# Two transformer blocks on one core: the first stage spreads the conditioning vector and sums the squares on TensorE, and takes the modulations of K-tile 1 earlier

### What does this kernel compute?

```
mods = silu(c) @ w_ada + b_ada            # c: 1024 values, w_ada: 1024 x 9216
sh1, sc1, gt1, ... = mods in nine parts of 1024
h = rmsnorm(x, g_pre) * (1 + sc1) + sh1   # rmsnorm: x / sqrt(mean(x*x) + 1e-6) * g
x = x + 0.5 * gt1 * rmsnorm(swiglu(h, w_gu1, w_dn1), g_post)
```

### What was edited?

The vector c is now eight columns of the table of columns; its broadcast transfer is dropped. ACT takes silu of these 128 x 8 values as soon as the table is there. PE multiplies each column, broadcast as stationary operand, with the identity into the banks SC0 and OV, so that all 1024 values stand on every partition; DVE copies the two banks to `silu_c`. ACT squares the even K-tiles of x and DVE the odd ones, and no squares are added on DVE: PE sums them, four matmuls for each of eight K-tiles, accumulating in `ST`. ACT loads the table of the root ahead of its squares. The modulations of K-tile 0 move behind the reciprocal on DVE. The modulations of K-tile 1 move ahead of the low parts of slabs 4 and 5, and the low part of h of K-tile 1 ahead of what K-tile 2 needs; the high part of slab 5 moves on ACT from behind K-tile 0 to behind K-tile 1. On SP slab 3 is fetched ahead of the modulation weights of K-tile 1. Counts of the semaphores follow.

```diff
@@ sync
-            sp.dma_start(silu_c[:, 0], A["cvec"][0:1].to_broadcast([P, D])).then_inc(c_in, 16)
             for z in range(4):
                 sp.dma_start(x[:, 2 * z:2 * z + 2], A["xt"][:, 2 * z:2 * z + 2]).then_inc(x_in[z], 16)
             first_mods(0)
-            first_slabs(0, 1, 2)
+            first_slabs(0, 1, 2, 3)
             first_mods(1)
-            first_slabs(3, 4, 5)
+            first_slabs(4, 5)
@@ scalar
-            act.wait_ge(c_in, 16)
-            nc.scalar.activation(silu_c[:, 0], silu_c[:, 0], ACT.Silu).then_inc(silu_c_done, 1)
-            for n in range(KT):
+            act.wait_ge(cols_in, 16)
+            nc.scalar.activation(c_cols, c_cols, ACT.Silu).then_inc(silu_c_done, 1)
+            table(ACT.Sqrt)
+            for n in range(0, KT, 2):
                 act.wait_ge(x_in[n // 2], 16)
                 nc.scalar.activation(y[:, n], x[:, n], ACT.Square).then_inc(sx_done, 1)
-            table(ACT.Sqrt)
-            act.wait_ge(x_sum, 2)
+            act.wait_ge(x_sum, 5)
...
-                for c in {0: (2, 3, 4, 5), 4: (6,), 5: (7,)}.get(n, ()):
+                for c in {0: (2, 3, 4), 1: (5,), 4: (6,), 5: (7,)}.get(n, ()):
                     high(c)
@@ vector
-            dve.wait_ge(sx_done, 2)
-            chain.link(V.tensor_tensor(ssacc[:], y[:, 0], y[:, 1], ALU.add))
-            for n in range(2, KT):
-                dve.wait_ge(sx_done, n + 1)
-                total = V.tensor_tensor(ssacc[:], ssacc[:], y[:, n], ALU.add)
-                if n < KT - 1:
-                    chain.link(total)
-            total.then_inc(x_sum, 1)
-            mods(0, 0)
+            for n in range(1, KT, 2):
+                dve.wait_ge(x_in[n // 2], 16)
+                V.tensor_tensor(y[:, n], x[:, n], x[:, n], ALU.mult).then_inc(x_sum, 1)
             dve.wait_ge(x_std, 1)
+            V.tensor_copy(silu_c[:, 0, 0:T], SC0)
+            chain.link(V.tensor_copy(silu_c[:, 0, T:D], OV[:]))
+            dve.wait_ge(x_std, 2)
             V.tensor_copy(sx[:], ST[:, 0:TT])
             V.reciprocal(rcol[:, 0:TT], rcol[:, 0:TT]).then_inc(x_std, 1)
+            mods(0, 0)
             mods(0, 1)
             set_pre(0)
...
             h_low(0)
-            for c in range(2, AHEAD):
-                low(c)
+            low(2)
+            low(3)
             for z in range(2):
                 mods(1, z)
             set_pre(1)
-            for n in range(1, KT - 1):
+            low(4)
+            low(5)
+            h_low(1)
+            scaled_x(2)
+            for z in range(2):
+                mods(2, z)
+            set_pre(2)
+            for n in range(2, KT - 1):
                 scaled_x(n + 1)
                 mods(n + 1, 0)
                 h_low(n)
@@ tensor
-            pe.wait_ge(x_sum, 1)
-            for t in range(TT):
-                ins = MM(ST[:, t:t + 1], ssacc[:, P * t:P * (t + 1)], ones[:, 0:1], start=True, stop=True)
+            pe.wait_ge(silu_c_done, 1)
+            pe.wait_ge(const_in, 32)
+            for j in range(KT):
+                ins = MM((SC0, OV)[j // 4][:, P * (j % 4):P * (j % 4 + 1)], c_cols[:, j:j + 1].to_broadcast([P, P]), ident[:],
+                         start=True, stop=True)
+            ins.then_inc(x_std, 1)
+            for n in range(KT):
+                if n % 2:
+                    pe.wait_ge(x_sum, (n + 1) // 2)
+                else:
+                    pe.wait_ge(sx_done, n // 2 + 1)
+                for t in range(TT):
+                    ins = MM(ST[:, t:t + 1], y[:, n, P * t:P * (t + 1)], ones[:, 0:1], start=n == 0 and t == 0, stop=n == KT - 1,
+                             skip_group_check=True)
             ins.then_inc(x_sum, 1)
-            pe.wait_ge(const_in, 32)
-            pe.wait_ge(x_std, 2)
+            pe.wait_ge(x_std, 3)
```

More of the change, by code:

```diff
@@ L53 @@
                ("norm1", 8), ("norm2", 8), ("norm3", 8), ("final", 8), ("b_a", 4), ("g_gla", 8),
-               ("b_f", 1), ("ret_norm", 4)])
+               ("b_f", 1), ("c", 8), ("ret_norm", 4)])
 FFN_SLABS = 2 * FT + 3 * KT
@@ L220, in build @@
         cols, post_s, sx = table[:, 0:NCOLS], table[:, NCOLS:NCOLS + 8], table[:, NCOLS + 8:NCOLS + 12]
+        c_cols = cols[:, COLS["c"]:COLS["c"] + KT]
         silu_at = cursor[0]
@@ L829, in mix1 @@
                 c, m = c + 2 * KT, m + 2 * KT
-                act.wait_ge(c_in, 32)
+                act.wait_ge(c_in, 16)
                 nc.scalar.activation(silu_c[:], silu_c[:], ACT.Silu).then_inc(silu_c_done, 1)
@@ L1150, in _ @@
             act.wait_ge(ready, 1)
-            act.wait_ge(c_in, 16)
-            nc.scalar.activation(silu_c[:, 0], silu_c[:, 0], ACT.Silu).then_inc(silu_c_done, 1)
-            for n in range(KT):
+            act.wait_ge(cols_in, 16)
+            nc.scalar.activation(c_cols, c_cols, ACT.Silu).then_inc(silu_c_done, 1)
+            table(ACT.Sqrt)
+            for n in range(0, KT, 2):
                 act.wait_ge(x_in[n // 2], 16)
                 nc.scalar.activation(y[:, n], x[:, n], ACT.Square).then_inc(sx_done, 1)
-            table(ACT.Sqrt)
-            act.wait_ge(x_sum, 2)
+            act.wait_ge(x_sum, 5)
             nc.scalar.activation(rcol[:, 0:TT], ST[:, 0:TT], ACT.Sqrt, scale=1.0 / D, bias=epsc[:, 0:1]).then_inc(x_std, 1)
             high(0)
-            act.wait_ge(x_std, 3)
+            act.wait_ge(x_std, 4)
             nc.scalar.activation(rstd[:], SC1, ACT.Copy).then_inc(x_std, 1)
@@ L1841, in _ @@
             chain.link(V.tensor_scalar(pre_b[:], cols[:, COLS["b_ada1"] + KT:COLS["b_ada1"] + 2 * KT], 1.0, None, ALU.add))
-            dve.wait_ge(silu_c_done, 1)
             def mods(n, z):
@@ L1870, in h_low @@
                 V.tensor_tensor(hl[:, n], (SC0, OV)[n % 2][:], hh[:, n], ALU.subtract).then_inc(h_done, 2)
-            dve.wait_ge(sx_done, 2)
-            chain.link(V.tensor_tensor(ssacc[:], y[:, 0], y[:, 1], ALU.add))
-            for n in range(2, KT):
-                dve.wait_ge(sx_done, n + 1)
-                total = V.tensor_tensor(ssacc[:], ssacc[:], y[:, n], ALU.add)
-                if n < KT - 1:
-                    chain.link(total)
-            total.then_inc(x_sum, 1)
-            mods(0, 0)
+            for n in range(1, KT, 2):
+                dve.wait_ge(x_in[n // 2], 16)
+                V.tensor_tensor(y[:, n], x[:, n], x[:, n], ALU.mult).then_inc(x_sum, 1)
             dve.wait_ge(x_std, 1)
+            V.tensor_copy(silu_c[:, 0, 0:T], SC0)
+            chain.link(V.tensor_copy(silu_c[:, 0, T:D], OV[:]))
+            dve.wait_ge(x_std, 2)
             V.tensor_copy(sx[:], ST[:, 0:TT])
             V.reciprocal(rcol[:, 0:TT], rcol[:, 0:TT]).then_inc(x_std, 1)
+            mods(0, 0)
             mods(0, 1)
             set_pre(0)
-            dve.wait_ge(x_std, 4)
+            dve.wait_ge(x_std, 5)
             scaled_x(0)
@@ L2018, in head @@
                                 if banks[s] is SC1:
-                                    pe.wait_ge(x_std, 4)
+                                    pe.wait_ge(x_std, 5)
                             ins = triple(banks[s][:], slot(c + s), k, hh[:, k], hl[:, k], k == 0, k == KT - 1)
@@ L2602, in _layout @@
              "norm3": c(i["norm3_w_2"]), "final": c(i["final_norm_w_2"]), "b_a": c(i["b_a"]), "g_gla": c(i["g_gla"]),
-             "b_f": b_f, "ret_norm": c(i["ret_norm_w_2"])}
+             "b_f": b_f, "c": c(i["c"]), "ret_norm": c(i["ret_norm_w_2"])}
     arrays = {"cols": np.concatenate([table[n] for n in COLS], 1)}
```

### What did one profiled run look like?

The page is one execution under the profiler, slowest core; times in us unless marked ns, Lnnn a source line. Parts: engine busy times, 40 slices in busy tenths (PEclk is TensorE's granted clock), DMA queues, the critical chain, the costliest instruction groups (busy, mean ns, idle before and its releaser), DMA issues.

```text
span 2603.4 us, 35693 instructions
## 1 busy us (share of the span) xinstructions
PE 2558.6 (98%) x12770; PEld 2095.1 (80%) x12770; DVE 1116.4 (43%) x2159; ACT 988.4 (38%) x1590; POOL 1046.8 (40%) x464
## 2 busy tenths in 40 slices
PE   6999999999999999999999999999999999999998
PEld 5888888888777888888889888889777678988887
DVE  7444336754444135644315543123544456322222
ACT  5222237444445334322334322233554344322221
POOL 0444454333323444544455444452222235244443
PEclk9999999999999999999999999999999999999999
DMA  7455532122222333455532554333112223223333
GB/s 293 150 192 192 184 130 75 61 71 85 85 91 79 105 97 122 159 193 192 181 122 79 198 193 145 104 122 104 49 56 76 82 78 113 65 97 97 97 105 97
DMA packets 78571, 313.72 MB, mean 121 GB/s; under 512 B 9072, under 2 KB 11888, under 8 KB 69008
## 3 DMA queue, kind: packets, MB, share of 16 engines
q1 hardware_dynamic: 65520, 238.61, 27.9%
q10 hardware_dynamic: 12960, 73.86, 8.0%
HBM read 310.31 MB, written 2.13 MB: 120 GB/s over the span
## 4 chain that ended last, share of the span: by engine, by line
PE 93%; DVE 4%; ACT 2%; issue 1%; DMA 0%; POOL 0%; DVEq 0%; ACTq 0%
PE bank L1929 26%; PE bank L1931 25%; PE bank L1930 25%; PE bank L1967 2%; PE bank L1968 2%; PE bank L1969 2%; PE pair L2178 1%; PE bank L2360 1%; PE pair L2250 1%; PE bank L2237 1%; PE pair L2388 1%; PE bank L2267 1%; PE bank L2368 1%; DVE xr L1275 0%; PE bank L2452 0%
## 5 line engine op out<-in xcount | busy, mean ns | idle before, releaser
L554 POOL TENSOR_TENSOR w_lo<-raw,w_hi 128x1024 fp32r<-128x1024 f32 x412 | 1008.3, 2450 | 1469.8 <-ACT w_hi L593 1469.8
L593 ACT ACTIVATE w_hi<-raw 128x1024 fp32r<-128x1024 f32 x420 | 443.8, 1059 | 1085.7 <-PE bank L1931 1035.4
L1929 PE MATMUL bank<-h_hi,w_hi 128*128 128x512 f32 x2064 | 825.4, 400 | 2.1 <-ACT vt L758 2.1
L1931 PE MATMUL bank<-h_hi,w_lo 128*128 128x512 f32 x2064 | 805.0, 390 | 0.0
L1930 PE MATMUL bank<-h_lo,w_hi 128*128 128x512 f32 x2064 | 804.2, 390 | 0.0
L1929 PEld LDWEIGHTS bank<-h_hi,w_hi 128*128 128x128 f32 x2064 | 388.1, 188 | 98.5 <-issue 19.2
L1931 PEld LDWEIGHTS bank<-h_hi,w_lo 128*128 128x128 f32 x2064 | 387.7, 188 | 82.6
L1930 PEld LDWEIGHTS bank<-h_lo,w_hi 128*128 128x128 f32 x2064 | 388.3, 188 | 79.8 <-issue 4.1
L1393 DVE TENSOR_TENSOR prod<-bank,rstd 128x512 f32<-128x512 f32 x87 | 60.2, 691 | 430.5 <-PE bank L1931 419.5
L1929 PE MATMUL bank<-act_hi,w_hi 128*128 128x512 f32 x616 | 239.6, 389 | 0.0
L1930 PE MATMUL bank<-act_lo,w_hi 128*128 128x512 f32 x616 | 239.6, 389 | 0.0
(11 more groups left out here) (439 smaller groups left out, 2994.4 us busy)
## 6 DMA issues: line engine op xcount, KB each, us to landing
raw<-slabs_dram SPq DMA_DIRECT2D x420, 512.0 KB, 3.5
adaw<-ada_dram ACTq DMA_DIRECT2D x62, 1024.0 KB, 6.8
ada<-ada_dram SPq DMA_DIRECT2D x8, 1024.0 KB, 20.3
x<-xt_dram SPq DMA_DIRECT2D x4, 512.0 KB, 8.2
adaw<-ada_dram SPq DMA_DIRECT2D x2, 1024.0 KB, 24.4
fneg<-fneg_scratch ACTq DMA_DIRECT2D x4, 512.0 KB, 3.7
sq<-fneg_scratch ACTq DMA_DIRECT2D x4, 512.0 KB, 3.6
w<-w_dram SPq DMA_DIRECT2D x1, 2048.0 KB, 8.0
```

Source lines behind the costliest of these rows:

```text
L554: nc.gpsimd.tensor_tensor(wl[s][:], raw[s][:], wh[s][:], ALU.subtract).then_inc(lo_done, 1)
L593: nc.scalar.activation(wh[s][:], raw[s][:], ACT.Copy).then_inc(hi_done, 1)
L1929: MM(out, wh[s][:, k], a, start=first and j == 0, stop=False)
L1931: ins = MM(out, wl[s][:, k], a, start=False, stop=end and j == len(tiles) - 1)
```

### How fast was the old version?

| | us |
|---|---|
| three timed runs | 2604.58, 2604.65, 2606.88 |
| median | 2604.65 |
| profiled execution | 2605.15 |
| its span | 2603.4 |

### What was predicted before the run?

PE was taken as the bound, the cost being the shift of the moment it runs gapless: 9.0 + 0 + 1.4 + 0.5 = +10.9 on 2605.15, less 0.5, gives 2615.6 us; range 2609.0 to 2618.8.

### What happened to the run time?

New time over old: 1.0049, so close to no change.

The changed kernel took 2618.07 us (median of five runs, 2616.33 to 2620.97), the kernel before 2605.01 on the same chip (2604.58 to 2606.88). The ratio is 1.0049 [1.0038, 1.0059]: 13.1 us slower, where +10.9 was forecast. Of all executions behind this document four took 2847 us or more; the ratios leave them out, the medians hold them. The profiled execution took 2617.49 us with a span of 2615.7, against 2605.15 and 2603.4 before, +12.3.

What follows compares the result with a forecast made beforehand.

Steps and rivals of the forecast that it cites:

- 80 passes at 0.21: Spreading of c (16 passes) and sums of squares (64) on PE: sum ends at 25.45 instead of 16.48, +9.0 us.
- Term 1: When PE may start on the conditioning vector, waiting for silu(c) and small constants: 8.5 us, bounds 7.6 and 8.7.
- X: Start of the first x times 1/rms on VectorE, 19.92 us before the change; forecast near 29.
- Term 3: From the end of PE's sum to X: root, reciprocal, spreading and copy unchanged at 3.44 us, 0 added (bounds 0 and +0.3).
- Term 4: New order on VectorE after X: idle of about 1.5 us before low 5, K-tile 2 at X + 19.2, not 17.85: +1.4.
- The clock in K-tiles 0 and 1: First projection: K-tile 0 is broken up, so K-tile 1 may partly run at 0.44 us a matmul; +0.5 taken.
- the clock comes up: Rival: PE's clock rises during the spreading and sum passes, costing +3.5 there, +4.9 in all, 2609.5 us; chance 0.18.
- 55 passes at 0.11 to the end: In the clock rival, after 25 passes at 0.21 us the remaining passes run at the upper clock; sum ends at 20.0.
- The rival on the other side: PE's sums hide under the squares, only the last K-tile's seen: sum ends at 13.3, total -1.3, 2603.4 us; chance 0.04.

### Why was the prediction right, and where its size was off?

- **Direction and mechanism: right.** At the lower clock PE takes 0.21 us a pass when one column is streamed and 0.21 to 0.23 when 128 are, so eight K-tiles cost eight times the passes of one. Forecast: 80 passes at 0.21, end 16.95 us after the start; measured: 17.19 (7.27 to 24.46), the 64 at 13.65 / 64 = 0.213. The adds taken from VectorE bought nothing: it waited 12.52 us, forecast "some 12".
- **Term 1, PE's start: 1.2 too late.** The constants landed 1.4 us sooner than the earlier trace rows had it, and 7.27 is 0.3 below the lower bound. That bound went wrong with the column table, which was put at 6.02 as in before; without the broadcast it was there at 5.04, and ScalarE's silu was through at 6.59. With it the sum ended at 24.46 instead of 25.45 and X moved by 8.0, not 9.0. Term 3 was 3.45 instead of 3.44.
- **Term 4, the order: right.** Forecast: 1.5 idle ahead of low 5, K-tile 1 at X + 13.6, K-tile 2 at X + 19.2, no gap later. Measured: 1.48, X + 13.75, X + 19.20 and none. The price of +1.4, though, holds against the one profile of before; in most profiles the old order comes to X + 19.3 or later by the clock, so there the reordering costs nothing.
- **The clock in K-tiles 0 and 1: +0.5 forecast, nothing measured.** It rose at 35.7, within K-tile 0 (starts 0.43 apart before, 0.24 behind), and K-tile 1 ran at the upper level throughout. First stage: +9.2 against +10.9.
- **The missed term: the eight columns.** The prediction costed every queue and no address. A table 32 bytes larger moved the tiles behind it by 64 bytes, and matmuls far from the edit went slower: +3.2 worked out for the down projections, 0.4 to 0.5 behind K-tile 2, +4.6 measured alone. "The change" names the eight columns in words; the line that widens the table is not in the diff shown there.
- **What remains.** 9.2 + 0.5 + 3.2 = 12.9, and the profiles differ by 12.3. Between them also stands a clock fall at 422 that the changed kernel's profile does not have (the earlier trace rows is the one of before; the shift between matched matmuls drops by 2.3 there), so some 1.7 us behind the first stage are not put down to anything. The same comparison has 1.2 of them between 800 and 1000 us, where neither profile's clock falls. Runs of one kernel differ by 2 to 6 us, and the terms can't be told more finely.
- **Luck in the number.** The time fell inside the range although the sum lacked a term: the first stage came out 1.7 below the forecast, and the missing term of 3.6 to 4.6 lies on top of it.
- **Luck in the pace.** That the passes stayed at 0.21 to the end is the course of one execution; in the repeat of the same kernel they did not. The row that the prediction chose 0.21 by doesn't carry the choice either. The products of 16 rows stand in all twelve profiles; within 5 us of their start the granted clock fell in seven, and in five it didn't, the changed kernel among them. There they begin at 429.88 (L2104), and the stretches that answer to the earlier trace rows read:

```profile
428.80:432.20 3.40, 3.40 (x16) 2.05 (x15) 0.00 (x0) 3.37 (x6) 2.20 (x1) 1.00 0.47 153
432.20:435.60 3.40, 3.40 (x20) 2.39 (x19) 0.30 (x1) 3.34 (x5) 2.48 (x2) 1.00 0.00 0
```

- **The rival "the clock comes up"** was not the first profile's course, but it is partly true in others: in three profiles of kernels with this sum the 64 passes took 10.54 to 10.66 us, in two 13.65. Its step of 55 passes at 0.11 to the end failed: in the earlier trace rows and in these kernels the upper level was lost again while PE showed as busy. The Trainium skill ("TensorE: Matmul & The Clock Gate", "What's actually happening") says that activity releases the throttle; read as busy time, that doesn't agree with the window of 7.40 us above, 7.37 of it busy at 0.50.
- **The rival on the other side**, sums hidden under the squares, was excluded by the pace. The gain that was to be had lay elsewhere: without the broadcast, and with the first two squares and all adds on VectorE, the sum starts 2.8 us earlier than before.

### What carries over to other kernels?

Cost a small float32 matmul by its passes: between 1 and 128 streamed columns the pace was the same here, and PE's one-column sums over eight tiles took 13.65 us where the sum over one takes 1.83. An engine off the critical path (VectorE's adds) was the cheaper place. When a diff changes the width of any tile, write down which tiles move, and compare the mean durations of untouched groups first; a few ns on 1848 matmuls are microseconds. A reordering on a feeding engine should be judged by how long an idle it leaves in front of PE, since that can be paid twice: behind one idle of 2.6 to 3.8 us K-tile 1 lost clock in five of six profiles, behind several shorter ones, which add up to 0.7 to 3.4, in one of six. That is a count over twelve profiles; no run varied the idle alone.

### What did the runs show of the hardware that was not expected?

- A 64-byte move of the streamed tiles takes the mean of a 512-column matmul from 389 ns to between 388 and 394, and that of a 256-column one that streams act_lo from 283 to between 278 and 280; moving act_lo without act_hi cost nearly twice as much (+8.6) as moving both with all that lies behind the table (+4.6).
- The clock's level in the first stage varies from one execution of the same kernel to the next: the changed kernel's 64 one-column passes took 13.65 us in one profile and 10.54 in another.
- Where it rose there, it did so at 10.6 in the last 128-column passes (tiles put back), at 12.2, 0.8 us into the one-column ones (the repeat), or between the two at 11.4 (high part 5 early); by 14.0, 15.6 and 14.8 it had fallen again amid the one-column ones, with PE busy.
